# A trunk of two encoder layers: the attention mask added by TensorE, rotary transposes by thirds, two panels rounded earlier

## The diff under test

The mask becomes a matmul: an identity times a mask tile in fp32r fills both score banks first, and the score matmuls accumulate onto it. VectorE takes the maxima straight from PSUM in one instruction, and the scale moves into the exponential, which reads PSUM and writes `probs`. Scores two pairs ahead wait for the exponentials instead of the mask. The transposes of rotated queries and keys wait for each third by itself. ScalarE rounds two panels of the output projection, and the mask and identity, ahead of its copies of the values. The copies of transposed probabilities are on ScalarE before and after; that hunk only moves a line break. The hunk left out declares the semaphore `mask_ready` and drops `masked`.

```diff
--- before.py
+++ after.py
@@ -120,6 +120,8 @@
         row_sum = sb("row_sum", [P, 3, 4], where=attn)
         denom = sb("denom", [P, 3, 4], where=attn)
         inv_denom = sb("inv_denom", [P, 3, 4], where=attn)
+        mask_r = sb("mask_r", [P, BANK], f32r, where=attn)
+        ident_r = sb("ident_r", [P, P], f32r, where=attn)
         attn.close()
 
         conv = ExitStack()
@@ -292,6 +295,9 @@
         def bank(i, a=0, b=BANK):
             return psum[:, i, a:b]
 
+        def score_rows(s, b, qb):
+            return bank(2 * (s % 2) + b, qb * T, qb * T + T)
+
         def heads_view(ap):
             return ap.rearrange("p (h s d) -> p h s d", s=2, d=HD // 2)
 
@@ -534,15 +540,18 @@
                     hi_ready if k == 3 else quarter_hi, 1)
             for n in range(1, 6):
                 round_panel(n)
+            act.wait_ge(consts_in, 16)
+            nc.scalar.activation(mask_r[:, :], consts[:, C_MASK:C_MASK + BANK], ACT.Copy).then_inc(mask_ready, 1)
+            nc.scalar.activation(ident_r[:, :], ident, ACT.Copy).then_inc(mask_ready, 1)
+            round_panel(N_WO)
+            round_panel(N_WO + 1)
             for tt in range(TT):
                 act.wait_ge(rope_terms, 5 + tt)
                 nc.scalar.activation(v[:, tt, :], bank(4 + tt, 256), ACT.Copy).then_inc(v_ready, 1)
-            round_panel(N_WO)
             for b in (0, 2, 4):
                 act.wait_ge(qkT_psum, b + 1)
                 nc.scalar.activation(qkT[:, 2 * b:2 * b + 2, :].rearrange("p k t -> p (k t)"), bank(b),
                                      ACT.Copy).then_inc(qkT_act, 1)
-            round_panel(N_WO + 1)
             round_panel(N_WO + 2)
 
 
@@ -551,19 +560,18 @@
                 if s < PAIRS:
                     k = s % 3
                     act.wait_ge(maxed, s + 1)
-                    if s >= 3:
-                        act.wait_ge(probs_ready, s - 2)
                     for i in range(4):
-                        nc.scalar.activation(probs[:, k, i, :], probs[:, k, i, :], ACT.Exp,
-                                             bias=neg_max[:, k, i:i + 1], accum_out=row_sum[:, k, i:i + 1])
+                        nc.scalar.activation(probs[:, k, i, :], score_rows(s, i // 2, i % 2), ACT.Exp,
+                                             bias=neg_max[:, k, i:i + 1], scale=HD ** -0.5,
+                                             accum_out=row_sum[:, k, i:i + 1])
                     nc.scalar.activation(sink_exp[:, k, :], sink_arg[:, k, :], ACT.Exp).then_inc(exped, 1)
                 if 1 <= s < PAIRS + 1:
                     j = s - 1
                     act.wait_ge(pT_psum, j + 1)
                     if j >= 2:
                         act.wait_ge(o_psum, j - 1)
-                    nc.scalar.activation(pT[:, j % 2, :, :, :].rearrange("p b k t -> p b (k t)"), psum[:, 4:6, :],
-                                         ACT.Copy).then_inc(pT_act, 1)
+                    nc.scalar.activation(pT[:, j % 2, :, :, :].rearrange("p b k t -> p b (k t)"),
+                                         psum[:, 4:6, :], ACT.Copy).then_inc(pT_act, 1)
                 if s >= 2:
                     j = s - 2
                     act.wait_ge(o_psum, j + 1)
@@ -769,27 +777,20 @@
                                       bank(b)).then_inc(qkT_dve, 1)
             dve.wait_ge(sink_in, 16)
             step(nc.vector.tensor_scalar(neg_sink[:, :], sink[:, :], -1.0, None, ALU.mult))
-            mask = consts[:, C_MASK:C_MASK + 512].unsqueeze(1).broadcast_to([P, 2, 512])
 
             for s in range(PAIRS + 3):
                 if s < PAIRS:
 
                     k = s % 3
                     dve.wait_ge(scores, s + 1)
-                    if s >= 3:
-                        dve.wait_ge(pT_psum, s - 2)
-                    for b in range(2):
-                        nc.vector.scalar_tensor_tensor(
-                            probs[:, k, 2 * b:2 * b + 2, :].rearrange("p q t -> p (q t)"), bank(2 * (s % 2) + b),
-                            HD ** -0.5, mask[:, 0, :], ALU.mult, ALU.add).then_inc(masked, 1)
-                    for b in range(2):
-                        dve.wait_ge(masked, 2 * s + b + 1)
-                        last = nc.vector.reduce_max(row_max[:, k, 2 * b:2 * b + 2], probs[:, k, 2 * b:2 * b + 2, :], AX.X)
+                    last = nc.vector.reduce_max(row_max[:, k, :].rearrange("p (b q) -> p b q", b=2),
+                                                psum[:, 2 * (s % 2):2 * (s % 2) + 2, :].rearrange(
+                                                    "p b (q t) -> p b q t", t=T), AX.X)
                     step(last)
                     first = (2 * (s // 4)) * 4 + s % 4
                     by_head = lambda t: t[:, k, :].rearrange("p (b q) -> p b q", b=2)
                     sinks = lambda t: t[:, first:first + 5:4].unsqueeze(2).broadcast_to([P, 2, 2])
-                    step(nc.vector.scalar_tensor_tensor(by_head(neg_max), by_head(row_max), -1.0, sinks(neg_sink),
+                    step(nc.vector.scalar_tensor_tensor(by_head(neg_max), by_head(row_max), -HD ** -0.5, sinks(neg_sink),
                                                         ALU.mult, ALU.min))
                     nc.vector.tensor_tensor(by_head(sink_arg), by_head(neg_max), sinks(sink), ALU.add).then_inc(maxed, 1)
                 if 1 <= s < PAIRS + 1:
@@ -1209,9 +1210,10 @@
                         continue
                     wait_xT(0, half)
                     wide_panel(N_QKV + 2 * c + half, None, half, (2 * c, 2 * c + 1), x_cols)
-            pe.wait_ge(v_ready, 2)
-            pe.wait_ge(rope_added, 6)
             for b in range(QT // 2):
+                pe.wait_ge(rope_added, 2 * (b // 2) + 2)
+                if b == 4:
+                    pe.wait_ge(v_ready, 2)
                 for j in (2 * b, 2 * b + 1):
                     for tt in range(TT):
                         at = (j % 2) * T + tt * P
@@ -1219,19 +1221,23 @@
                 last.then_inc(qkT_psum, 1)
             pe.wait_ge(qkT_act, 3)
             pe.wait_ge(qkT_dve, 2)
+            pe.wait_ge(mask_ready, 2)
 
 
 
             for s in range(PAIRS + 3):
                 if s < PAIRS:
                     if s >= 2:
-                        pe.wait_ge(masked, 2 * (s - 1))
+                        pe.wait_ge(exped, s - 1)
+                    for b in range(2):
+                        nc.tensor.matmul(bank(2 * (s % 2) + b), ident_r[:, :], mask_r[:, :], start=True,
+                                         stop=False, skip_group_check=True)
                     for b in range(2):
                         for qb in range(TT):
                             rows = slice(HD * b, HD * b + HD)
-                            last = nc.tensor.matmul(bank(2 * (s % 2) + b, qb * T, qb * T + T),
+                            last = nc.tensor.matmul(score_rows(s, b, qb),
                                                     qkT[rows, s, qb * P:qb * P + P], qkT[rows, PAIRS + s // 4, :],
-                                                    start=True, stop=True)
+                                                    start=False, stop=True, skip_group_check=True)
                     last.then_inc(scores, 1)
                 if 2 <= s < PAIRS + 2:
                     j = s - 2
@@ -1258,7 +1264,7 @@
                                                     start=kt == 0, stop=kt == 1)
                     last.then_inc(o_psum, 1)
             pe.wait_ge(o_lo, PAIRS)
-            pe.wait_ge(masked, 2 * PAIRS)
+            pe.wait_ge(exped, PAIRS)
             x_tiles = [lambda kk, tt, i=i: x_cols(2 * i + kk, tt) for i in range(4)]
             for i in range(2):
                 tall_panel(N_WO + i, None, ((0, 1), (2, 3)), x_tiles[i], i == 0)
@@ -1519,7 +1525,7 @@
     keys = np.arange(T)
     for qb in range(TT):
         far = np.abs(keys[None, :] - (qb * P + r)[:, None]) > 128
-        c[:, C_MASK + qb * T:C_MASK + qb * T + T] = np.where(far, np.float32(-1e30), np.float32(0))
+        c[:, C_MASK + qb * T:C_MASK + qb * T + T] = np.where(far, np.float32(-2.0 ** 100), np.float32(0))
     inv_freq = np.float32(10000.0) ** (-np.arange(0, HD, 2, dtype=np.float32) / np.float32(HD))
     for tt in range(TT):
         ang = (tt * P + r).astype(np.float32)[:, None] * inv_freq[None, :]
```

More of the change, by code:

```diff
@@ L202, in build @@
         qkT_psum, qkT_act, qkT_dve = sem("qkT_psum"), sem("qkT_act"), sem("qkT_dve")
-        scores, masked, maxed, exped = sem("scores"), sem("masked"), sem("maxed"), sem("exped")
+        mask_ready = sem("mask_ready")
+        scores, maxed, exped = sem("scores"), sem("maxed"), sem("exped")
         probs_ready = sem("probs_ready")
```

## The program it belongs to

```python
def windowed_gqa(x, w_qkv, sink, w_o):
    ...
    q = rope(q, cos, sin).reshape(B, nb, BLOCK, N_KV_HEADS, GROUP, HEAD_DIM)
    k = rope(k, cos, sin)
    ...
    kb, vb = band(k), band(v)
    s = jnp.einsum('bnqkgd,bnjkd->bnkgqj', q, kb).astype(jnp.float32) * (HEAD_DIM ** -0.5)
    ...
    valid = (jnp.abs(kpos - qpos) <= WINDOW) & (kpos >= 0) & (kpos < S)
    s = jnp.where(valid[None, :, None, None], s, NEG_INF)
    sk = sink.astype(jnp.float32).reshape(N_KV_HEADS, GROUP)[None, None, :, :, None, None]
    m = jnp.maximum(jnp.max(s, axis=-1, keepdims=True), sk)
    p = jnp.exp(s - m)
    p = p / (jnp.sum(p, axis=-1, keepdims=True) + jnp.exp(sk - m))
    o = jnp.einsum('bnkgqj,bnjkd->bnqkgd', p.astype(vb.dtype), vb)
    return o.reshape(B, S, N_HEADS * HEAD_DIM) @ w_o
...
def reference(...):
    for i in range(DEPTH):
        ...   # mix: windowed_gqa in layer 0, conformer_conv in layer 1
        x = layer_norm(DN_ALPHA * x + mix, ln_mix_g[i], ln_mix_b[i])
        ...   # ffn: swiglu in layer 0, moe_swiglu (top 2 of 8 experts) in layer 1
        x = layer_norm(DN_ALPHA * x + ffn, ln_ffn_g[i], ln_ffn_b[i])
    return x
```

## Where the time went without the edit

| what | value |
| --- | --- |
| median of three runs | 1671.63 us (1670.21 to 1671.78) |
| the profiled execution, its own time | 1671.32 us |
| its span in the trace | 1669.5 us |
| busy in the span: PE, DVE, ACT, POOL | 94%, 70%, 55%, 8% |
| attention loop (55.0 to 98.0 us): PE, DVE, ACT busy | 28.77, 38.17, 32.24 us |
| granted TensorE clock in that stretch | 0.88 |

### One profiled run, no edit

One profiled execution on the slowest core, in us unless ns is written; L12 is line 12 of the kernel. 1 busy time (PEld: TensorE's weight loads), 2 busy tenths in 40 slices (PEclk: granted clock), 3 DMA queues, 4 the chain that ended last, 5 costly groups with the idle time before them and its releaser, 6 DMA issues.

```text
span 1669.5 us, 19993 instructions
## 1 busy us (share of the span) xinstructions
PE 1567.6 (94%) x7453; PEld 1267.4 (76%) x7454; DVE 1174.1 (70%) x910; ACT 921.1 (55%) x706; POOL 128.6 (8%) x101
## 2 busy tenths in 40 slices
PE   7789999999878999999997999999999999999993
PEld 6567888879567888888885887887887887887882
DVE  4775444457674887444444888888888888888886
ACT  3635343333243776333434777777777777777772
POOL 1003000002411001000001001001001001001000
PEclk9899999999986999999998999999999999999997
DMA  9337555544534998555554999999999999999992
GB/s 282 113 126 214 183 195 182 178 149 153 160 126 144 374 365 304 199 176 176 191 187 148 361 367 350 362 364 353 373 364 353 379 366 350 373 365 361 363 359 76
DMA packets 190582, 440.94 MB, mean 264 GB/s; under 512 B 11845, under 2 KB 15102, under 8 KB 190529
## 3 DMA queue, kind: packets, MB, share of 16 engines
q1 hardware_dynamic: 182320, 428.79, 73.0%
q0 software_dynamic: 6928, 10.24, 1.9%
q10 hardware_dynamic: 1280, 1.16, 0.3%
HBM read 439.76 MB, written 10.49 MB: 270 GB/s over the span
## 4 chain that ended last, share of the span: by engine, by line
PE 89%; DVE 6%; issue 1%; ACT 1%; POOL 1%; DMA 1%; ACTq 0%; SPq 0%; DVEq 0%; POOLq 0%
PE psum L1111 28%; PE psum L1113 28%; PE psum L1112 28%; PE psum L1292 2%; POOL tap_mats L457 1%; DVE w_lo L729 1%; ACT w_hi L520 1%; PE psum L1426 1%; PE psum L1364 1%; DVE probs L782 1%; DVE row_max L787 1%; DVE stats L832 1%; DMA X<-in_x_dram 0%; DVE X L846 0%; PE psum L1463 0%
## 5 line engine op out<-in xcount | busy, mean ns | idle before, releaser
L729 DVE TENSOR_TENSOR w_lo<-raw,w_hi 128x2048 fp32r<-128x2048 f32 x401 | 918.1, 2295 | 321.2 <-ACT w_hi L520 315.8
L520 ACT ACTIVATE w_hi<-raw 128x2048 fp32r<-128x2048 f32 x401 | 766.9, 1915 | 362.4 <-PE psum L1113 333.3
L1111 PE MATMUL psum<-w_hi,xg_hi 128*128 128x512 f32 x1008 | 405.3, 402 | 11.6 <-issue 9.5
L1113 PE MATMUL psum<-w_hi,xg_lo 128*128 128x512 f32 x1008 | 401.3, 398 | 0.0
L1112 PE MATMUL psum<-w_lo,xg_hi 128*128 128x512 f32 x1008 | 398.7, 396 | 0.0
L1111 PE MATMUL psum<-w_hi,hT_hi 128*128 128x512 f32 x616 | 245.5, 398 | 4.8 <-DVE hT_lo L874 4.8
L1113 PE MATMUL psum<-w_hi,hT_lo 128*128 128x512 f32 x616 | 245.1, 398 | 0.0
L1112 PE MATMUL psum<-w_lo,hT_hi 128*128 128x512 f32 x616 | 244.2, 396 | 0.0
L1111 PEld LDWEIGHTS psum<-w_hi,xg_hi 128*128 128x128 f32 x1008 | 190.3, 189 | 59.9 <-issue 11.7
L1113 PEld LDWEIGHTS psum<-w_hi,xg_lo 128*128 128x128 f32 x1008 | 190.3, 189 | 46.0
L1112 PEld LDWEIGHTS psum<-w_lo,xg_hi 128*128 128x128 f32 x1008 | 190.5, 189 | 44.5
(11 more groups left out here) (173 smaller groups left out, 1000.2 us busy)
## 6 DMA issues: line engine op xcount, KB each, us to landing
raw<-in_moe_w_gate_dram SPq DMA_DIRECT2D x114, 1024.0 KB, 7.3
raw<-in_moe_w_up_dram SPq DMA_DIRECT2D x112, 1024.0 KB, 7.0
raw<-in_moe_w_down_dram SPq DMA_DIRECT2D x112, 1024.0 KB, 7.0
raw<-in_ffn_w_gate_dram SPq DMA_DIRECT2D x14, 1024.0 KB, 5.1
raw<-in_ffn_w_up_dram SPq DMA_DIRECT2D x14, 1024.0 KB, 5.1
raw<-in_ffn_w_down_dram SPq DMA_DIRECT2D x14, 1024.0 KB, 4.8
raw<-in_conv_pw_w_dram SPq DMA_DIRECT2D x12, 1024.0 KB, 5.0
raw<-in_attn_w_qkv_dram SPq DMA_DIRECT2D x5, 1024.0 KB, 13.4
```

The source lines that it names most:

```text
L520: nc.scalar.activation(w_hi[:, n0 % SPLIT, :], raw[:, n0 % RAW, :], ACT.Copy).then_inc(hi_ready, 1)
L729: nc.vector.tensor_tensor(w_lo[:, n0 % SPLIT, :], raw[:, n0 % RAW, :], w_hi[:, n0 % SPLIT, :].bitcast(fp32), ALU.subtract).then_inc(lo_rea ...
L1111: nc.tensor.matmul(o, st[0], mv[0], start=start, stop=False)
L1113: return nc.tensor.matmul(o, st[1], mv[0], start=False, stop=stop)
```

## A guess before measuring

VectorE was taken to pace the attention stage. The loop's 5.6 us and the earlier first scores' 3.2 us summed to 8.8 us, less half a microsecond for hand-overs: 1663.3 us, range 1660.0 to 1667.5 us.

## Timing with the edit

Change in run time: -0.48%.

| what | before | after |
| --- | --- | --- |
| median of five runs, us | 1671.63 (1670.21 to 1674.06) | 1663.51 (1661.41 to 1665.61) |
| ratio of after to before | | 0.9952 (95% interval 0.9938 to 0.9966) |
| span of the profiled execution, us | 1669.5 | 1661.0 |
| last third of the rotary products to first scores, us | 47.97 to 55.20: 7.23 | 49.05 to 52.80: 3.75 |
| first scores to output projection, us | 55.20 to 97.97: 42.77 | 52.80 to 89.72: 36.92 |

The account below looks back on a forecast made before the run.

Parts of the forecast that it names:

- VectorE bound the attention: Attention stage: VectorE sets the pace, one pass over eight pairs of heads every 4.57 us, 1.20 us of it masking.
- a saving there would reach the end: After the attention: the output projection waits for the last pair and later layers follow in order; no separate size.
- The pass was forecast at 3.75 us: Attention loop: with masking moved, the three engines come close to each other; 3.75 us a pass, 0.8 us less.
- the loop in which scores wait for exponentials: Attention loop: scores two pairs ahead wait for exponentials, transposes and values queue behind on TensorE; pass taken as 3.75 us.
- The loop was forecast to save 5.6 us: Attention loop: 0.8 us less a pass over seven passes, 5.6 us in all.
- half a microsecond for hand-overs at its end: End of the attention stage: half a microsecond given back from the 8.8 us sum.
- Seven passes at the steady saving of 0.8 us: Attention loop: the count of passes behind the 5.6 us saving.
- The early transposes: Ahead of the loop: sixteen of 20 rotary transposes run while the last third is finished; first scores about 3.2 us earlier.
- The two weight panels of the output projection: ScalarE ahead of the values: rounding uses idle time and keeps out of the first exponentials' way; no size given.
- The strongest way to a slower kernel: Attention loop: TensorE's clock at its lower level throughout, pass near 7 us, kernel about 1685 us; any slower result 0.04.
- ScalarE, which took over the read of the scores: Attention loop: ScalarE reads the scores itself, at 3.6 us a pass without panel rounding.

## Looking back

### Why the prediction was right

It forecast 1663.3 us; measured were 1663.51 us, and 1664.77 us when the changed kernel ran again. The mechanism held: VectorE let go of the loop, and TensorE became its pace. That the number came out within 0.2 us is in part luck. The stretch ahead of the rotary products was 1.1 us longer than before, which is scatter (it ran from 47.67 to 49.05 us in eight profiles), and the drain of the loop gained 1.0 us from a higher clock, which was not forecast and was still there with the mask put back; the two cancel.

The main cause of the gain is the pace of the attention loop. VectorE spent 1.20 us of each 4.57 us pass on masking and set the pace; with the mask added by TensorE, TensorE sets it, at 3.77 us. With the mask put back on VectorE alone, the kernel took 1668.15 us, which is 4.6 us of the 8.1 us gained (3.4 us against the second median, 1664.77 us), and the pass went back to 4.58 us. In the trace the loop was then 4.84 us longer.

- That VectorE bound the attention, and that a saving there would reach the end, held: what follows the stage took the same time in both profiles within 0.25 us. So close a match is chance, as that part took from 1569.0 to 1572.5 us in the eight profiles.
- The pass was forecast at 3.75 us, from TensorE's 3.2 us with two matmuls of 0.23 us added and 0.1 us for the loop in which scores wait for exponentials. It was 3.77 us. TensorE turned out to be the engine that ends last: it is busy without a gap, and with each mask matmul issued twice the pass grew by just the time of the added matmuls, to 4.23 us. The split was a little off, with errors that cancel: the mask pair takes 0.66 us of the chain, not 0.46, the rest 3.1 us, not 3.2, and waiting takes none.
- The loop was forecast to save 5.6 us less half a microsecond for hand-overs at its end, 5.1 us. It saved 5.85 us, but 1.0 us of that stayed when the mask went back to VectorE (41.76 us against 42.77 us before): from the last steady pass on the granted clock was 1.00 in that run, and 0.90 in the kernel before. The mask's own part is 4.84 us, a little under the forecast. Seven passes at the steady saving of 0.8 us were too many: the first passes ran at a clock of 0.87, and only three were at the steady pace.
- The early transposes were forecast to bring the first scores forward by 3.2 us. They came 3.5 us earlier, counted from the last third of the rotary products. With this part alone undone the kernel took 1667.27 us, 3.8 us and 2.5 us more than the two medians of the whole change. The clock, which the forecast left out here, helped: the block of 20 transposes ran at 0.58 when it stood behind a wait of 2.5 us, and the 16 early ones at 1.00.
- The two weight panels of the output projection that ScalarE rounds earlier were said to keep it out of the way of the first exponentials, but had no price. What they kept clear were the copies of the transposed queries and keys. With them alone put back in their old places the kernel took 1665.05 us, too close to 1663.51 and 1664.77 us to tell by itself, and the first scores came 1.5 us later in the trace. So 1.5 us of the forecast 3.2 hung on this edit: before, a rounding of 1.9 us ran while TensorE was still transposing, and with early transposes it would have stood in front of the waiting copies.
- The strongest way to a slower kernel, a TensorE clock at its lower level throughout, did not come about. The granted clock of the loop rose from 0.88 (55.20 to 97.97 us before) to 0.95 (52.80 to 89.72 us after). The lower level showed only in the passes right after a wait of 2.1 us for the first exponentials, where transposes of 1.0 us took 1.9 us (granted clock 0.50 from 60.2 to 63.0 us).

Two choices behind the sum also held. The maximum is no dearer from PSUM: two instructions over 512 elements each, from SBUF, took 1.27 us before, and one over 1024 elements from PSUM takes 1.23 us after. By the Trainium skill, "VectorE: DVE Perf Modes", section "The perf-mode tier table", a reduction runs at its plain rate from SBUF and from PSUM alike; the two durations here agree with that. And ScalarE, which took over the read of the scores, stays below the pace, busy for 9.97 of 11.32 us in three passes.

What stays open: with each mask matmul issued four times the stage was about 8 us longer in the trace, yet the median was only 4.0 us above that of the changed kernel beside it (1668.80 to 1664.77 us). A higher clock over the whole execution fits (0.970 to 0.972 in its runs, 0.968 to 0.971 in those of the changed kernel), but is not shown to be the cause.

### What to carry to other kernels

When three engines share a pipelined loop, add up each engine's work in one pass from the timeline. The pass becomes the largest of the three sums, and work is worth moving only until they meet: here VectorE at 4.57 us could give 1.2 us to a TensorE at 3.2 us, and no more is to be had by emptying VectorE further. An edit that uses idle time for one order of events may become a cost in another, so a reordering is priced together with the change that makes its neighbours early.

### What the runs showed of the hardware

Two profiles of the same changed kernel differ by 3.5 us outside the stage that was changed, and part of it is TensorE's clock. The first panel ran with matmuls 0.43 us apart until 19.05 us in one profile of the changed kernel and until 16.05 us in the next, and 0.23 us apart after that; the last third of the rotary products then began at 49.05 us and at 47.67 us. That this is the lower level, 1.2 GHz, is read from the spacing: it is that of 351.0 to 353.5 us in the first profile, where the granted clock was 0.50, while the column shows 1.00 for the first panel. At the end of the dense layer, where TensorE is idle for 2.4 of 18 us, the clock fell in one profile and not in the other (0.91 and 1.00 over 18 us). The Trainium skill, "TensorE: Matmul & The Clock Gate", section "What's actually happening", says that the monitor behind the clock runs freely and does not restart with the kernel, so that the point of change moves from run to run; the two profiles agree with that for the first panel. For changes of 0.2% the lengths of the stages in the trace therefore say more than a few times do.

A mask seeded by TensorE costs more than its columns: two mask matmuls of 512 columns take 0.66 us of the chain, four 1.13 us and eight 2.04 us. That is 0.23 us for each and 0.20 us that does not grow; in the timeline it lies at the change from the mask to the scores.

Exponentials of 256 elements start 0.45 us apart when they read PSUM, and started 0.49 us apart when they read SBUF, so ScalarE lost nothing by reading the scores itself.
